# Up-projection of a two-block network: the four sums of weight quarters all on VectorE

### What does this kernel compute?

```python
def second_block(x, ...):
    for l in range(2):                       # LAYERS
        ...                                  # mixers, output projection, residual
        h = rmsnorm(x, g_ffn_pre[l])
        x = x + rmsnorm(conv_geglu_ffn(h, ffn_w_up[l], ffn_conv[l], ffn_w_down[l]), g_ffn_post[l])

def conv_geglu_ffn(h, w_up, conv_w, w_down):
    up = causal_depthwise_conv(h @ w_up, conv_w)      # h: 256 x 1024, w_up: 1024 x 5632
    gate, val = jnp.split(up, 2, axis=-1)
    return (jax.nn.gelu(gate, approximate=True) * val) @ w_down
```

### Which lines change?

All four sums on VectorE.

GpSimd no longer makes sums 1 and 2; it only sums the tokens. VectorE makes sums 1 and 2 of the next slab at the end of each of its steps (those of slab 2 while the direct slabs run), and sums 3 and 4 in the slab's own step. The addition behind product seven now stands after the one behind product two. The two semaphores for the sums become one; one semaphore is renamed.

```diff
                 def summed(j, n):
                     m = j - FIRST_SUMMED
-                    pe.wait_ge(S("weights_summed" if n < 3 else "weights_summed_late"),
-                               due("weights_summed", 2 * m + (n + 1) % 2 + 1))
+                    pe.wait_ge(S("weights_summed"), due("weights_summed", 4 * m + n))
                     return wsum[:, m % 3, n - 1, :].rearrange("p (k c) -> p k c", k=4)
...
-                            sp.wait_ge(S("up_products"), products_due("four", SL3[before][1]))
-                            sp.wait_ge(S("weights_summed"), due("weights_summed", 2 * n))
-                            sp.wait_ge(S("weights_summed_late"), due("weights_summed_late", 2 * n))
+                            sp.wait_ge(S("sum_products"), products_due("four", SL3[before][1]))
+                            sp.wait_ge(S("weights_summed"), due("weights_summed", 4 * n))
...
+                def weight_sum(j, n):
+
+                    m = j - FIRST_SUMMED
+                    i = where3[("up", j)]
+                    quarter = ring[:, i % 3, :].rearrange("p (v k q) -> p v k q", v=2, k=2)
+                    (a11, a12), (a21, a22) = [[quarter[:, v, k, :] for k in range(2)] for v in range(2)]
+                    to = [wsum[:, m % 3, q_, :] for q_ in range(4)]
+                    if n == 1:
+                        dve.wait_ge(ll[i % 3], total3[i % 3] * l + loads3[i])
+                        if m >= 3:
+                            dve.wait_ge(S("sum_products"), products_due("three", j - 3))
+                    elif n % 2 == 0:
+                        dve.wait_ge(S("weights_summed"), due("weights_summed", 4 * m + n - 1))
+                    a, b_, op = ((a21, a22, ALU.add), (to[0], a11, ALU.subtract), (a11, a21, ALU.subtract),
+                                 (a12, to[1], ALU.subtract))[n - 1]
+                    V.tensor_tensor(to[n - 1], a, b_, op).then_inc(S("weights_summed"), 1)
+
                 for j in range(FIRST_SUMMED):
+                    if j:
+                        weight_sum(FIRST_SUMMED, 1)
+                        weight_sum(FIRST_SUMMED, 2)
                     for v in range(2):
...
-                def sum_weights_late(j):
...
-                    V.tensor_tensor(wsum[:, m % 3, 2, :], quarter[:, 0, 0, :], quarter[:, 1, 0, :], ALU.subtract)\
-                        .then_inc(S("weights_summed_late"), 1)
-                    dve.wait_ge(S("weights_summed"), due("weights_summed", 2 * m + 2))
-                    V.tensor_tensor(wsum[:, m % 3, 3, :], quarter[:, 0, 1, :], wsum[:, m % 3, 1, :], ALU.subtract)\
-                        .then_inc(S("weights_summed_late"), 1)
...
                 for j in range(FIRST_SUMMED, FFT // 2 + 2):
                     m = j - 2
                     if m >= FIRST_SUMMED:
...
-                    if FIRST_SUMMED < j <= FFT // 2:
-                        dve.wait_ge(S("held_copied"), held_due(j - 1, 2))
-                        dve.wait_ge(S("up_products"), products_due("seven", j - 1))
-                        V.tensor_tensor(upc[:, (j - 1) % 2, 2:4, th(1)], held[:, 1, (j - 1) % 2],
-                                        two(ph3.place(("A", j - 1))), ALU.add).then_inc(S("fourth_read"), 1)
                     if j < FFT // 2:
...
                         V.tensor_tensor(upc[:, j % 2, 0:2, th(0)], held[:, 0, j % 2], two(b), ALU.add)\
                             .then_inc(psum_free[b], 1)
                         ph3.freed(dve, ("B", j))
-                        sum_weights_late(j)
+                    if FIRST_SUMMED < j <= FFT // 2:
+                        dve.wait_ge(S("held_copied"), held_due(j - 1, 2))
+                        dve.wait_ge(S("sum_products"), products_due("seven", j - 1))
+                        V.tensor_tensor(upc[:, (j - 1) % 2, 2:4, th(1)], held[:, 1, (j - 1) % 2],
+                                        two(ph3.place(("A", j - 1))), ALU.add).then_inc(S("fourth_read"), 1)
+                    if j < FFT // 2:
+                        weight_sum(j, 3)
+                        weight_sum(j, 4)
                     if m >= FIRST_SUMMED:
                         gate(m)
+                    if j < LAST_UP:
+                        weight_sum(j + 1, 1)
+                        weight_sum(j + 1, 2)
...
-                    nc.gpsimd.tensor_tensor(to[0], a21, a22, ALU.add).then_inc(S("weights_summed"), 1)
-                    pool.wait_ge(S("weights_summed"), due("weights_summed", 2 * m + 1))
-                    nc.gpsimd.tensor_tensor(to[1], to[0], a11, ALU.subtract).then_inc(S("weights_summed"), 1)
...
-                sum_weights(FIRST_SUMMED)
                 sum_tokens()
-                for j in range(FIRST_SUMMED + 1, FFT // 2):
-                    sum_weights(j)
```

More of the change, by code:

```diff
@@ L73 @@
     "x_new": 8, "zt_ready": 1,
-    "weights_summed": 18, "weights_summed_late": 18, "tokens_summed": 4, "up_products": 63, "held_copied": 27, "fourth_read": 9, "value_conv": 9,
+    "weights_summed": 36, "tokens_summed": 4, "sum_products": 63, "held_copied": 27, "fourth_read": 9, "value_conv": 9,
 }
@@ L278, in products_due @@
         def products_due(name, j):
-            return due("up_products", product_at[(name, j)])
+            return due("sum_products", product_at[(name, j)])
         class Chain:
@@ L1363, in product @@
                                       stop=(end and i == 1 and k == 3), skip_group_check=True)
-                    last.then_inc(S("up_products"), 1)
+                    last.then_inc(S("sum_products"), 1)
                 def one_and_two(j):
@@ L1974, in _ @@
                         for n, (step, at) in enumerate((("one", "A"), ("five", "D"), ("six", "A"))):
-                            act.wait_ge(S("up_products"), products_due(step, j))
+                            act.wait_ge(S("sum_products"), products_due(step, j))
                             A(held[:, n, j % 2], two(ph3.place((at, j))), ACT.Copy).then_inc(S("held_copied"), 1)
                     if FIRST_SUMMED < j <= FFT // 2:
-                        act.wait_ge(S("up_products"), products_due("four", j - 1))
+                        act.wait_ge(S("sum_products"), products_due("four", j - 1))
                         b = ph3.place(("A", j - 1))
@@ L2736, in _ @@
                         dve.wait_ge(S("held_copied"), held_due(m, 3))
-                        dve.wait_ge(S("up_products"), products_due("three", m))
+                        dve.wait_ge(S("sum_products"), products_due("three", m))
                         b = ph3.place(("D", m))
@@ L2745, in _ @@
                         link(up_conv(m, 1, [upc[:, m % 2, 2 + i, :] for i in range(2)]))
-                    if FIRST_SUMMED < j <= FFT // 2:
-                        dve.wait_ge(S("held_copied"), held_due(j - 1, 2))
-                        dve.wait_ge(S("up_products"), products_due("seven", j - 1))
-                        V.tensor_tensor(upc[:, (j - 1) % 2, 2:4, th(1)], held[:, 1, (j - 1) % 2],
-                                        two(ph3.place(("A", j - 1))), ALU.add).then_inc(S("fourth_read"), 1)
                     if j < FFT // 2:
                         dve.wait_ge(S("held_copied"), held_due(j, 1))
-                        dve.wait_ge(S("up_products"), products_due("two", j))
+                        dve.wait_ge(S("sum_products"), products_due("two", j))
                         b = ph3.place(("B", j))
```

### What did one profiled run look like?

How to read it: one execution, slowest core, us unless ns; L and a number is a source line. 1 busy time by engine, 2 the same in 40 slices (tenths; PEclk the granted TensorE clock), 3 DMA queues, 4 the chain that set the end, 5 groups by cost and what they waited for, 6 DMA issues and landing times.

```text
span 1765.8 us, 25399 instructions
## 1 busy us (share of the span) xinstructions
PE 1714.2 (97%) x10916; PEld 1324.1 (75%) x10916; DVE 733.4 (42%) x1391; ACT 319.6 (18%) x527; POOL 181.5 (10%) x130
## 2 busy tenths in 40 slices
PE   6999999999999999999999999999999999999998
PEld 3447898974454545454698989999899898999988
DVE  3007513151111111111269544698146944469922
ACT  2004302030000000000125222111011522211101
POOL 1200000000000000000102110352000221044300
PEclk9999999999999999999999999999999999999999
DMA  9763313638999999999542123445434212335541
GB/s 381 285 247 106 134 51 140 238 147 344 428 428 428 428 428 428 428 428 428 197 144 96 49 96 96 144 157 178 167 115 143 96 49 96 96 119 168 172 162 48
DMA packets 116857, 375.79 MB, mean 213 GB/s; under 512 B 12730, under 2 KB 62242, under 8 KB 101280
## 3 DMA queue, kind: packets, MB, share of 16 engines
q1 hardware_dynamic: 115380, 373.54, 55.0%
q0 software_dynamic: 1216, 0.89, 0.2%
q10 hardware_dynamic: 172, 0.05, 0.0%
HBM read 373.41 MB, written 1.05 MB: 212 GB/s over the span
## 4 chain that ended last, share of the span: by engine, by line
PE 76%; DMA 15%; DVE 6%; ACT 1%; issue 1%; SPq 0%; DVEq 0%
PE PS L583 26%; DMA ring<-in_moe_w_dram 15%; PE PS L1362 13%; PE PS L904 8%; PE PS L1416 6%; PE PS L1326 3%; PE PS L1301 3%; PE PS L1437 2%; PE PS L935 2%; PE PS L804 2%; PE PS L1016 1%; PE PS L618 1%; DVE arena L2410 1%; PE PS L877 1%; PE PS L1025 1%
## 5 line engine op out<-in xcount | busy, mean ns | idle before, releaser
L583 PE MATMUL PS<-arena,ring 128*128 128x256 f32 (+1 forms) x1344 | 311.3, 392 | 4.4 <-DVE arena L2048 3.3
L583 PEld LDWEIGHTS PS<-arena,ring 128*128 128x128 f32 x1344 | 254.1, 190 | 56.2 <-issue 18.0
L904 PE MATMUL PS<-ring,arena 128*64 128x512 f32 x1024 | 225.1, 593 | 7.7 <-DMA ring<-in_moe_w_dram 6.6
L1362 PE MATMUL PS<-arena,ring 128*128 128x128 f32 x2016 | 226.1, 275 | 0.0
L1362 PEld LDWEIGHTS PS<-arena,ring 128*128 128x128 f32 x2016 | 225.9, 192 | 0.2
L904 PEld LDWEIGHTS PS<-ring,arena 128*64 128x64 f32 x1024 | 74.2, 137 | 155.4 <-issue 155.3
L935 PE MATMUL PS<-ring,arena 128*64 128x512 f32 x512 | 113.4, 595 | 0.5 <-ACT arena L1773 0.5
L1416 PE MATMUL PS<-arena,ring 128*128 128x256 f32 x512 | 111.5, 379 | 0.0
L1416 PEld LDWEIGHTS PS<-arena,ring 128*128 128x128 f32 x512 | 96.9, 190 | 12.9
L2328 DVE TENSOR_TENSOR arena<-arena,PS 128x512 f32<-128x512 f32 x16 | 16.8, 1052 | 214.9 <-PE PS L904 214.9
L583 PE MATMUL PS<-arena 128*128 128x128 f32 (+3 forms) x704 | 87.3, 282 | 6.8 <-DVE arena L2621 3.2
(11 more groups left out here) (408 smaller groups left out, 1980.3 us busy)
## 6 DMA issues: line engine op xcount, KB each, us to landing
ring<-in_moe_w_dram SPq DMA_DIRECT2D x96, 2048.0 KB, 16.5
ring<-in_w_in_dram SPq DMA_DIRECT2D x23, 2048.0 KB, 8.4
ring<-in_ffn_w_up_dram SPq DMA_DIRECT2D x44, 1024.0 KB, 7.5
ring<-in_w_mod_dram SPq DMA_DIRECT2D x24, 1024.0 KB, 10.0
ring<-in_ffn_w_down_dram SPq DMA_DIRECT2D x10, 2048.0 KB, 7.8
ring<-in_w_out_dram SPq DMA_DIRECT2D x4, 2048.0 KB, 7.9
ring<-in_w_gla_br_dram SPq DMA_DIRECT2D x2, 2048.0 KB, 7.8
ring<-in_w_o_dram SPq DMA_DIRECT2D x2, 2048.0 KB, 8.3
```

Of the source, the lines that this page charges most:

```text
L583: last = mm(PS[:, b, place] if not isinstance(place, tuple) else PS[place[0], b, place[1]], lhsT(k), rhs(k), start=(k == 0), stop=(k == K ...
L904: last = mm(PS[e * SLOTS:(e + 1) * SLOTS, 4 + j, :], hg[:, k, e * SLOTS:(e + 1) * SLOTS], expert_slab(2 * j + e, KT)[:, k, :], start=(k == ...
L1362: last = mm(PS[:, b, th(i)], w4[:, k, th(i)], b4[:, k, :], start=(first and i == 0 and k == 0), stop=(end and i == 1 and k == 3), skip_gro ...
```

### How long did it take before?

| what | value |
|---|---|
| time, median of 3 runs | 1770.36 us (1769.17 to 1772.99) |
| the profiled execution's own time | 1767.6 us |
| its span in the profile | 1765.8 us |
| TensorE (PE) busy | 1714.2 us, 97% of the span |
| VectorE (DVE) busy | 733.4 us, 42% |
| ScalarE (ACT) busy | 319.6 us, 18% |
| GpSimd (POOL) busy | 181.5 us, 10% |
| granted TensorE clock, mean | 0.998 of full speed |

### Did it help?

The edit hardly moved the run time (-0.21%).

| what | before | after |
|---|---|---|
| median of 20 executions | 1772.80 us (1766.26 to 1775.58) | 1768.55 us (1765.73 to 1770.84) |
| mean of the same | 1771.4 us | 1768.1 us |
| executions above 1771 us | 12 of 20 | 0 of 20 |
| the profiled execution | 1767.6 us, span 1765.8 us | 1765.73 us, span 1763.9 us |
| VectorE busy | 733.4 us | 725.3 us |

The ratio is 0.9979, with a 95% interval of 0.9971 to 0.9988: faster by 0.21%. (The ratios in this document are estimates over all executions, not quotients of the medians, which here would be 0.9976.) The lowest times differ by 0.5 us, the highest by 4.7 us. The change cuts off the upper end of the spread; the table counts executions above 1771 us, as the slowest of the changed kernel took 1770.84 us.

The account below looks back on a forecast made before the run. The prediction took TensorE to bound the up-projection, where the change acts, with VectorE's work fitting within TensorE's step. It summed 1770.4 + 0 = 1770.4 us, with a range of 1767.5 to 1774 us.

Parts of the forecast that it names:

- TensorE was busy all through the stage and no product waited, so the change can save nothing there: Second layer's up-projection: TensorE busy 25.00 of 25.00 us, product matmuls waiting 0.0 us, so the change saves nothing.
- VectorE is held up by GpSimd, and alone each sum costs 1.22 us: VectorE's sums in the up-projection, 1532 ns in the median, all cost 1.22 us once GpSimd is idle.
- VectorE's step will be 11.6 us: Up-projection: sums 4.9, convolutions 4.8, three additions 1.2 and gate 0.7 make 11.6 us against TensorE's 12.5.
- The moved addition and the first sums come in time: Up-projection: first two sums five us ahead of product five; addition ends about 6 us in, product four follows at 9.0.
- The sum starts from 1770.4 us and gains 0: Whole kernel: 1770.4 us before the change, 0 us gained and 0 lost, so 1770.4 us after.
- the forecast range: Whole kernel's time after the change: between 1767.5 and 1774 us.
- The strongest way to slower, sums that stay long for another reason: Up-projection: half the sums stay 2.51 us, VectorE's step is 14.2 us, adding about 25 us; slower by over 0.2%: 0.07.

### Why was the prediction wrong: the profile showed an execution without the stall?

The main cause of the 0.21% is a stall that many executions of the old kernel had and the profiled one had not. In the traces a GpSimd sum of two weight quarters and a VectorE instruction on two operands in SBUF did not run side by side; the later one lasted beyond the end of the earlier (3.38 us for a VectorE sum that takes 1.22 us alone). With half of the sums on GpSimd, VectorE was held so often that its step took up to 13.3 us against TensorE's 12.5 us; TensorE then waited, 3.4 us in the execution of 1774.3 us that was traced, and lost another 1.9 us as the clock fell behind the wait, 5.3 us together. With all sums on VectorE it is busy for 11.2 of 12.5 us in both traces of the changed kernel. With GpSimd's sums simply left out of the old kernel, the time fell from 1772.9 to 1768.2 us; with VectorE's left out instead, from 1772.6 to 1768.9 us. Either makes room on VectorE: it is then busy for 8.8 or 6.5 of 12.5 us. With only the order of the two additions changed, the long executions stayed (4 of 12 above 1771 us, median 1769.9 us, as for the old kernel in one of its own series). The share of executions above 1771 us fits: 47 of 76 for the old kernel over four series (12 of 20, 17 of 21, 14 of 23 and 4 of 12), 0 of 27 for the changed one, 0 of 7 and 0 of 12 for the two kernels with half of the sums left out. Only one stalled execution was traced; that the other long ones stalled in the same way is inferred from these counts. The size of the gain is less sure than its cause: beside the series with 4 of 12 long executions (1769.7 us) the changed kernel timed with it (1768.2 us) gains 1.5 us, and beside the two other series of the old kernel that it was timed with, 4.2 and 4.7 us.

The warning was in the profile of the old kernel. Windows of one step (start and end, length, then the busy time of TensorE, of its weight loads, of VectorE, ScalarE and GpSimd) have VectorE busy for 12.25 of 12.50 us in both layers:

```profile
1200.00:1212.50 12.50, 12.50 (x114) 12.50 (x114) 12.25 (x19) 2.05 (x5) 5.55 (x3) 1.00 0.54 169
...
1600.00:1612.50 12.50, 12.50 (x115) 12.50 (x114) 12.25 (x19) 2.05 (x5) 5.57 (x2) 1.00 0.51 167
```

Point by point:

- *TensorE was busy all through the stage and no product waited, so the change can save nothing there.* This is the step that failed. It was true of the execution in the profile, which at 1767.6 us lies 5.2 us under the kernel's median of 20 executions. In an execution of 1774.3 us of the same kernel the products waited 3.4 us. The prediction read a window of 25 us, from 1585 us, in which VectorE was busy for 22.58 us; its first 2.5 us, with VectorE busy for 0.64 us, hide that the rest was full (12.19 of 12.50, then 9.75 of 10.00 us). It counted only the danger that more work makes VectorE late, not that it might be late already.
- *VectorE is held up by GpSimd, and alone each sum costs 1.22 us.* Right: 1217 to 1226 ns for all 72 sums once GpSimd was idle. What it did not draw from this is that the holds were already costing time. With idle additions given back to GpSimd they took 1657 ns in the mean and the kernel 1810 us. The Trainium skill, in "SBUF — State Buffer", section "SBUF: two separate sides", says that the two engines share a pair of SBUF ports as an exclusive lock when VectorE's instruction has two SBUF inputs and GpSimd's reads SBUF, and that whichever starts first has it for its whole instruction; the traces agree (3.38 us where GpSimd began 0.2 us earlier, 1.22 us where it began 0.2 us later).
- *VectorE's step will be 11.6 us.* Measured 11.23 us of every 12.50. The additions were put at a third of a sum "by the number of elements", which would be a quarter (256 of 1024 columns); they last 0.42 us each, so the third was the better figure, by luck.
- *The moved addition and the first sums come in time.* They did: no product waited in two traces of the changed kernel.
- *The sum starts from 1770.4 us and gains 0.* The starting value was the median of three executions; over 20 it is 1772.8 us. The measured 1768.55 us lies in the forecast range by luck: the starting value was 2.4 us too low and the gain of 4.2 us between medians was missing, and the two partly cancel. A gain of over 0.2% was given a chance of only 0.05.
- *The strongest way to slower, sums that stay long for another reason.* It did not happen: no sum of the changed kernel passed 1226 ns. With idle additions on GpSimd the sums did grow, and the time rose by more than the 25 us of that forecast, to 1810 us.

What stays open: why one series of the same kernel has 17 of 21 executions above 1771 us and another 4 of 12. The moment at which a slab lands decides single collisions, as two traces show; what sets these moments was not tried. The smaller spread that the changed kernel keeps, 1766 to 1771 us, goes with the mean granted clock (0.999: 1765.7 to 1766.9 us; 0.997: 1768.1 to 1769.0 us; 0.995: 1769.3 to 1770.8 us). A second trace of it, at 0.995, was 3.5 us behind the first by the start of the second layer's products, with the same 107.20 us for them: 1.9 us of it by 397 us, 1.7 us more between the two layers' products. At the first place its granted clock was 0.90 and 0.93 in the windows from 370 to 390 us, against 1.00 in the first trace.

### What carries over to other kernels?

An engine off the critical path that is busy for 98% of a step can already be a bottleneck in some executions, even where the profile shows no wait; look at its busy time in windows of one step, and at how far the profiled execution lies from the median, before concluding that relief is worth nothing. Splitting work on SBUF operands between VectorE and GpSimd gained nothing here, as each had to wait for the other: two sums of 1.22 us were cheaper on VectorE than the collisions with the same sums on GpSimd (11.2 against 12.3 us busy of 12.5), and no product waited in two traces. When the difference sought is 0.2%, time the old kernel against itself: here that alone gave 0.9986. Count the long executions too, as medians hide two kinds of execution.

### What did the runs show of the hardware?

- Only instructions with all their tensors in SBUF were held by GpSimd: sums up to 3.38 us, gates up to 2.85, one convolution instruction 2.56 and not 0.48. The additions of an SBUF operand to one in PSUM (L2739, L2749, L2755) never passed 423 ns in the 54 instances of each of two traces; in the first trace 17 of them ran while a GpSimd sum was under way, such as the one at 1579.68 us inside the sum that began at 1579.54 us. A tensor-scalar on one SBUF tensor (L2408) was held as well: 349 ns in the median, 1191 ns at most in the first trace.
- The hold is mutual: GpSimd's sum, 2347 ns at the shortest, lasted up to 3442 ns.
- Behind a wait of 3.4 us on a TensorE that had been busy without a gap, the granted clock was 0.86 in the mean of 12.5 us. Wait and clock together cost 5.3 us for 3.4, and with idle additions on GpSimd 37.6 us for 24.4: both times about one and a half times the wait. Behind the same wait of 2.4 us between the layers the granted clock was 1.00 in the first trace of the old kernel and 0.66 for 5 us in the second of the changed one, so one execution does not tell what a wait costs.
- A held instruction shows in two ways: as a long duration (3.38 us for a sum) or, within a group, as time before it that nothing explains ("issue" in the chain of waits, 2.32 us ahead of the convolution's last instruction in the stalled step).
